# An RMS-norm gain applied once on VectorE ahead of the hi/lo split, in a twelve-stage fp32 network

### What does this kernel compute?

```python
def rmsnorm(x, w=None):
    xf = x.astype(jnp.float32)
    y = xf * lax.rsqrt(jnp.mean(xf * xf, axis=-1, keepdims=True) + EPS)
    if w is not None:
        y = y * w.astype(jnp.float32)
    return y.astype(x.dtype)

def swiglu(h, w_up, w_down):
    gate, up = jnp.split(h @ w_up, 2, axis=-1)
    return (jax.nn.silu(gate) * up) @ w_down

# first block, twice:   x += 0.5*swiglu(rmsnorm(x)); x += mixer(rmsnorm(x)); x += 0.5*swiglu(rmsnorm(x))
# second block:         x += rwkv(rmsnorm(x)); x += swiglu(rmsnorm(x))
#                       x += sparse(rmsnorm(x)); x += experts(rmsnorm(x))      (8 experts, 2 per token)
```

### Which lines change?

Before, the gain is an operand of both writers of the split: ScalarE writes `hi` as bank times gain, and VectorE writes `lo` as bank times gain minus `hi`, one 128x128 block at a time, since the gain of a block is one value per partition. After, VectorE first multiplies each bank of 128x512 by its four columns of gain, spread along the free axis, into `O` in SBUF (all four banks of the norm, one after the other); ScalarE copies the product to `hi` in one instruction of 128x512; then VectorE subtracts `hi` from the product, again 128x512 at a time. So a norm has four multiplications, four copies and four subtractions where it had sixteen copies and sixteen fused operations.

```diff
         def norm_vector(dve, n):
             for t in range(TT):
                 rstd_vector(dve, n, t)
                 dve.tensor_scalar(O[:, t, :], X[:, t, :], rstd[:, t:t + 1], None, ALU.mult) \
                    .then_inc(*norm.vector(f"norm {n} xn {t}"))
-            for t, q in places(KT, range(TT)):
-                dve.wait_ge(*after(f"norm {n} hi {t} {q}"))
-                src = bank(f"norm {n} turn {t} {q}")
-                for k in range(4):
-                    at = normed(t, q, k)
-                    dve.scalar_tensor_tensor(hT_lo[at], src[:, k * P:(k + 1) * P], gain_of(n)[:, q + k:q + k + 1], hT_hi[at].bitcast(F32),
-                                             ALU.mult, ALU.subtract).then_inc(*norm.vector(f"norm {n} hT {t} {q}"))
-                marks[f"used norm {n} turn {t} {q}"] = marks[f"norm {n} hT {t} {q}"]
+            turn_vector(dve, f"norm {n}", norm, KT, columns[:, KT * NETWORK[n][1]:KT * (NETWORK[n][1] + 1)])
 
         def norm_turned_scalar(act, n):
-            for t, q in places(KT, range(TT)):
-                act.wait_ge(*after(f"norm {n} turn {t} {q}"))
-                src = bank(f"norm {n} turn {t} {q}")
-                for k in range(4):
-                    act.activation(hT_hi[normed(t, q, k)], src[:, k * P:(k + 1) * P], ACT.Copy, scale=gain_of(n)[:, q + k:q + k + 1]) \
-                       .then_inc(*norm.scalar(f"norm {n} hi {t} {q}"))
+            turn_scalar(act, f"norm {n}", norm, KT, gained_=True)
...
-        def turn_vector(dve, name, stage, tiles, ts=range(TT)):
+        def turn_vector(dve, name, stage, tiles, gain=None, ts=range(TT)):
+            if gain is not None:
+                for t, q in places(tiles, ts):
+                    dve.wait_ge(*after(f"{name} turn {t} {q}"))
+                    src, (_, whole) = four(bank(f"{name} turn {t} {q}")), turned(t, q)
+                    dve.tensor_tensor(whole, src, wide(gain[:, q:q + 4], P), ALU.mult).then_inc(*stage.vector(f"used {name} turn {t} {q}"))
             for t, q in places(tiles, ts):
                 dve.wait_ge(*after(f"{name} hi {t} {q}"))
-                at, _ = turned(t, q)
-                dve.tensor_tensor(hT_lo[at], four(bank(f"{name} turn {t} {q}")), hT_hi[at].bitcast(F32), ALU.subtract) \
-                   .then_inc(*stage.vector(f"{name} hT {t} {q}"))
-                marks[f"used {name} turn {t} {q}"] = marks[f"{name} hT {t} {q}"]
-
-        def turn_scalar(act, name, stage, tiles, ts=range(TT)):
+                at, whole = turned(t, q)
+                src = four(bank(f"{name} turn {t} {q}")) if gain is None else whole
+                dve.tensor_tensor(hT_lo[at], src, hT_hi[at].bitcast(F32), ALU.subtract).then_inc(*stage.vector(f"{name} hT {t} {q}"))
+                if gain is None:
+                    marks[f"used {name} turn {t} {q}"] = marks[f"{name} hT {t} {q}"]
+
+        def turn_scalar(act, name, stage, tiles, ts=range(TT), gained_=False):
             for t, q in places(tiles, ts):
-                act.wait_ge(*after(f"{name} turn {t} {q}"))
-                act.activation(hT_hi[turned(t, q)[0]], four(bank(f"{name} turn {t} {q}")), ACT.Copy).then_inc(*stage.scalar(f"{name} hi {t} {q}"))
+                at, whole = turned(t, q)
+                if gained_:
+                    act.wait_ge(*after(f"used {name} turn {t} {q}"))
+                else:
+                    act.wait_ge(*after(f"{name} turn {t} {q}"))
+                src = whole if gained_ else four(bank(f"{name} turn {t} {q}"))
+                act.activation(hT_hi[at], src, ACT.Copy).then_inc(*stage.scalar(f"{name} hi {t} {q}"))
```

More of the change, by code:

```diff
@@ L310, in rstd_vector @@
             dve.wait_ge(*norm.vector.so_far())
[L312 to L318, removed]
         def norm_vector(dve, n):
```

### What does the profiler show before the change?

How to read it: one execution, slowest core, us unless ns; L and a number is a source line. 1 busy time by engine, 2 the same in 40 slices (tenths; PEclk the granted TensorE clock), 3 DMA queues, 4 the chain that set the end, 5 groups by cost and what they waited for, 6 DMA issues and landing times.

```text
span 2438.8 us, 38785 instructions
## 1 busy us (share of the span) xinstructions
PE 2143.1 (88%) x14460; PEld 2001.9 (82%) x14460; DVE 1519.5 (62%) x2044; ACT 1081.1 (44%) x1605; POOL 679.4 (28%) x275
## 2 busy tenths in 40 slices
PE   6999987999999977999867879999867888979787
PEld 6998977999899966999857878999867877868686
DVE  4556855555555575555574355555754886868686
ACT  4344534443444435434532134435443655646464
POOL 2222221232223311222202222323200443434343
PEclk9999988999999988999978779999987999989899
DMA  7554402555455423555410025554412775767574
GB/s 300 192 194 138 168 14 104 171 182 190 158 195 182 164 78 104 173 189 194 151 52 1 1 78 172 182 189 163 175 44 88 270 277 184 285 225 286 202 291 164
DMA packets 73268, 400.68 MB, mean 164 GB/s; under 512 B 8240, under 2 KB 8368, under 8 KB 41136
## 3 DMA queue, kind: packets, MB, share of 16 engines
q1 hardware_dynamic: 72704, 397.22, 46.9%
q10 hardware_dynamic: 432, 1.57, 0.2%
HBM read 397.71 MB, written 1.05 MB: 164 GB/s over the span
## 4 chain that ended last, share of the span: by engine, by line
PE 71%; DVE 17%; issue 5%; ACT 3%; DMA 3%; DVEq 0%; POOL 0%; SPq 0%; ACTq 0%; PEld 0%; PEldq 0%
PE psum L288 20%; PE psum L289 20%; PE psum L290 19%; DVE w_lo L272 6%; DMA ring<-in_stream 3%; PE psum L700 1%; PE psum L708 1%; DVE hT_lo L330 1%; PE psum L713 1%; PE psum L2137 1%; ACT w_hi L265 1%; PE psum L2150 1%; PE psum L352 1%; DVE act_hi L2414 1%; DVE O L943 1%
## 5 line engine op out<-in xcount | busy, mean ns | idle before, releaser
L272 DVE TENSOR_TENSOR w_lo<-ring,w_hi 128x1024 fp32r<-128x1024 f32 x496 | 864.0, 1768 | 430.1 <-ACT w_hi L265 428.9
L278 POOL TENSOR_TENSOR w_lo<-ring,w_hi 128x1024 fp32r<-128x1024 f32 x248 | 631.3, 2546 | 1541.3 <-ACT w_hi L265 1541.3
L265 ACT ACTIVATE w_hi<-ring 128x1024 fp32r<-128x1024 f32 x744 | 737.9, 1053 | 439.8 <-PE psum L290 254.5
L288 PE MATMUL psum<-hT_hi,w_hi 128*128 128x256 f32 x2096 | 590.0, 281 | 19.7 <-DVE hT_lo L330 13.1
L289 PE MATMUL psum<-hT_lo,w_hi 128*128 128x256 f32 x2096 | 588.9, 281 | 0.0
L290 PE MATMUL psum<-hT_hi,w_lo 128*128 128x256 f32 x2096 | 588.8, 281 | 0.0
L288 PE MATMUL psum<-w_hi,hT_hi 128*128 128x256 f32 (+1 forms) x1216 | 394.9, 325 | 54.7 <-issue 26.7
L288 PEld LDWEIGHTS psum<-hT_hi,w_hi 128*128 128x128 f32 x2096 | 398.4, 190 | 26.1 <-issue 19.6
L289 PEld LDWEIGHTS psum<-hT_lo,w_hi 128*128 128x128 f32 x2096 | 398.5, 190 | 3.9
L290 PEld LDWEIGHTS psum<-hT_hi,w_lo 128*128 128x128 f32 x2096 | 398.5, 190 | 0.0
L289 PE MATMUL psum<-w_lo,hT_hi 128*128 128x256 f32 (+1 forms) x1216 | 378.4, 311 | 0.0
(11 more groups left out here) (440 smaller groups left out, 1992.8 us busy)
## 6 DMA issues: line engine op xcount, KB each, us to landing
ring<-in_stream SPq DMA_DIRECT2D x248, 1024.0 KB, 5.1
ring<-in_stream SPq DMA_DIRECT2D x248, 512.0 KB, 4.3
tables<-in_tables SPq DMA_DIRECT2D x1, 2517.0 KB, 20.4
gain_row<-in_gains ACTq DMA_DIRECT2D x3, 512.0 KB, 3.7
rows<-in_rows SPq DMA_DIRECT2D x1, 1288.0 KB, 23.1
X<-in_x SPq DMA_DIRECT2D x1, 1024.0 KB, 5.0
result<-X SPq DMA_DIRECT2D x2, 512.0 KB, 2.7
columns<-in_columns SPq DMA_DIRECT2D x1, 993.0 KB, 15.1
```

The costliest lines, as they stand in the source:

```text
L265: act.activation(part(w_hi, g, i), ring[:, k, i * PART:(i + 1) * PART], ACT.Copy) \
L272: dve.tensor_tensor(part(w_lo, g, i), ring[:, k, i * PART:(i + 1) * PART], part(w_hi, g, i).bitcast(F32), ALU.subtract) \
L278: pool.tensor_tensor(part(w_lo, g, 2), ring[:, k, 2 * PART:STEP], part(w_hi, g, 2).bitcast(F32), ALU.subtract) \
L288: pe.matmul(out_, w[0], x[0], start=first, stop=False, skip_group_check=True)
```

### What were the times without the change?

| what | before |
|---|---|
| median of 3 executions | 2440.55 us (2440.51 to 2444.12) |
| profiled execution, its own time | 2440.55 us |
| its span in the profile | 2438.8 us |
| TensorE busy | 2143.1 us (88%) |
| VectorE busy | 1519.5 us (62%) |
| ScalarE busy | 1081.1 us (44%) |
| chain that ended last, shares | TensorE 71%, VectorE 17%, issue 5%, ScalarE 3%, DMA 3% |
| L339, `hT_hi`, ScalarE, 160 instructions of 128x128 | 414 ns median alone, 4.23 us for the 16 of a norm |
| L330, `hT_lo`, VectorE, 160 instructions of 128x128 | 343 ns median alone |

### What happened to the run time?

New time over old: 1.0055, so slower.

| what | after |
|---|---|
| median of 5 executions | 2454.4 us (2448.54 to 2455.49) |
| kernel before beside it, median of 5 | 2440.55 us (2437.74 to 2444.12) |
| ratio to before, 95% interval | 1.0055 (1.0041 to 1.007) |
| span of the profiled execution | 2453.1 us |

The change made the kernel slower by 13.85 us by the medians, 0.55% by the ratio. Three further executions of the kernel after, which are not in this median, took 2456.01 to 2458.72 us.

The account below looks back on a forecast made before the run. The prediction took TensorE's path to run through VectorE's queue at the ten norms. Delays of 3.6 + 0.4 + 4.2, about 8 us, were taken as 7, giving 2447.5 us, range 2442 to 2453.

Parts of the forecast that it names:

- VectorE, not ScalarE, sets the norm's end: At the ten norms TensorE waits for VectorE's lo half, 1.99 us in the ffn at 614 us; ScalarE is ahead.
- The price of an instruction of 128x512: VectorE at the norms: a further 128x512 instruction in a row costs about 0.605 us, eight about 4.9 us.
- Six stages: Five ffns and delta wait for the third quarter: some 0.5 us later each, up to 0.75, together about 3.6 us.
- Attention, rwkv and sparse: First matmul needs only the first quarter, whose subtraction stands behind all four multiplications: 1.4 us later, three times, 4.2 us.
- moe loses 0.4 us: The norm of moe, whose first matmul waits for the last quarter, loses some 0.4 us.
- The sum 3.6 + 0.4 + 4.2: Whole kernel: the six stages, moe, and attention with rwkv and sparse add up to about 8 us of slowdown.
- Later waits may hide some: After the norms: later waits may hide part of the about 8 us, so 7 us was taken.
- later starts taken up by other waits: Rival: waits for weights or activations end when they do now, leaving about 2441 us; chance of within 0.2%: 0.26.

Follow-up runs that it names:

- the mixed order: Kernel after, a norm's multiplications and subtractions interleaved (two multiplications, subtraction, multiplication, two subtractions, multiplication, subtraction) instead of four then four: 2447.57 us, ratio to before 1.0028.

### Why was the prediction wrong: a second cause, outside the norms?

The main cause of the slowdown is what was forecast: VectorE's queue at the ten norms. All four multiplications stand ahead of the first subtraction, so the lo half that the first matmul waits for comes later. Summed over the ten norms, TensorE's first matmul was 8.51 us later after the change, and with nothing but the order of these eight instructions altered the norms won back 6.22 us and the kernel took 2447.57 us in place of 2454.4. The second cause, which the forecast had not seen, is a stall of VectorE of 4.60 us in the moe stage: the change shifted VectorE's later code, and without that shift the stall is gone.

The forecast was 2447.5 us, in a range of 2442 to 2453, and 2454.4 was measured. Point by point:

- **VectorE, not ScalarE, sets the norm's end: right.** In the ffn at 614 us TensorE started right behind the subtraction of the third quarter.
- **The price of an instruction of 128x512, 0.605 us each in a row: right.** Four subtractions took 2.49 us, 0.62 each.
- **Six stages lose 0.5 to 0.75 us each, 3.6 in sum: right in the sum.** They lost 0.64 to 0.71 in the five ffns and 0.33 in delta, 3.79 in sum. Two of these entries are uncertain by some 0.4: with the same executed work as before and only unexecuted instructions added, delta took 6.08 us in place of 6.53 and the ffn at 614 us 6.02 in place of 6.41, and against that profile the ten norms are 9.34 us longer and not 8.51.
- **Attention, rwkv and sparse lose 1.4 us each, 4.2 in sum: right.** They lost 1.67, 1.55 and 1.21, 4.43 in sum. In attention the first matmul started 3.59 us after the first multiplication began, where it had been 1.28 us after the first fused block.
- **moe loses 0.4 us: right**, it lost 0.29.
- **The sum 3.6 + 0.4 + 4.2, about 8 us, holds the norms alone: this step failed.** The forecast took only the executed work into account and put everything outside the norms at nothing without a reason, but the change also took 80 instructions out of VectorE's code. The arm of the branch that VectorE jumps into for the experts moved with them, and VectorE stood still for 4.60 us between two equal instructions that it had run back to back before. TensorE, which waits for their result, waited 10.44 us in place of 5.74.
- **"Later waits may hide some": did not come true.** 7 us was taken where the terms summed to 8; the norms gave 8.51. Nor were the later starts taken up by other waits, which would have left about 2441 us.

That the place of the code makes the gap was shown from both sides. With 80 instructions that are never executed put into the other arm, so that the taken arm lies where it lay before the change, the gap vanished and the kernel took 2450.55 us. With 48 such instructions in the kernel before the change, a gap of 3.13 us appeared between the same two instructions, and the time rose from 2439.7 to 2445.29 us. With the gap (after the change, in the other order of the eight instructions, with the 48 instructions) the moe stage behind its first matmul was longer than before the change by 5.55, 8.08 and 2.66 us; with the arm moved back it was within 0.03 us of the time before, and with the arm moved back and the other order together 0.89 longer. (The 8.08 us are 3.65 more than the gap of that kernel, without a named cause.) That contention with the weight loads issued in that stretch makes the gap by itself is ruled out: those loads are issued in the same stretch with the gap and without it. That they lengthen it is not ruled out: in the kernel after, from 1880.62 to 1885.22 us, the queue of the weight loads filled 100% of the DMA engines' time.

The Trainium skill, page "Runtime: NRT & Kernel Launch", section "Instruction fetch mechanics", says that a taken branch whose target is not in the engine's current window of code makes the engine wait for a fetch. The traces agree in part. The jump itself shows no wait, in any of the kernels: VectorE's work goes on across it, and it is taken that the sequencer jumps while the weight splitting, 4.62 us of it after the change, is still in VectorE's queue. The gap comes behind the arm's first two executed instructions. The two places of the arm at which it shows, 80 instructions earlier and 48 later than in the kernel before the change, are 128 instructions apart. That fits code fetched in blocks of 128 instructions: an arm that begins just ahead of the end of its block needs the next block at once. The same section of that page of the Trainium skill gives refills of 16 KiB as 256 instructions. The packets of the smaller fetch queue, whose number fell from 34 to 32 with the change while the larger queue kept its 98, are about 8 KB here (0.26 MB in 32), which at that size is 128; the places and the packets of these runs thus speak for blocks of half the size that this section of the Trainium skill names.

The times of these packets agree with a second fetch behind the first. In all six kernels two of them move while VectorE splits the weights, and two more 4.4 to 6.1 us behind those. In the three kernels with the gap the second two fall into it, and VectorE goes on 1.3 to 1.5 us after the later of them ends; a further packet follows 2.8 to 3.1 us after VectorE goes on. In the three without the gap VectorE has made both tiles before the second two move, and no further packet follows for 30 us. Which packet belongs to which engine the traces do not say, so this last step is inferred.

Two points stay open. The gap and the norms make 13.1 of the 14.3 us between the two profiled spans; the rest, about 1 us in the moe stage, has no named cause. And the stage bodies differ by up to 1.7 us between profiles; they sum to 0.2 us here, but that may be luck, since between two profiles of the same executed work, the kernel before and the same with 48 unexecuted instructions, they sum to 2.8 us. The cause is read for one of them, the ffn behind delta: 1.57 us longer after the change, but 1.78 us longer too with the 48 unexecuted instructions alone. The granted clock of TensorE accounts for that one. The stretch from 430 to 436 us, in the kernel before, the kernel after, and the kernel before with the unexecuted instructions (length; busy time and count of TensorE, its weight loads, VectorE, ScalarE and GpSimd; the clock as a share of 2.4 GHz; DMA share and GB/s):

```profile
430.00:436.00 6.00, 5.87 (x50) 5.91 (x51) 3.28 (x6) 3.02 (x3) 0.00 (x0) 1.00 0.26 56
```

```profile
430.00:436.00 6.00, 5.82 (x36) 5.85 (x37) 2.90 (x4) 2.07 (x2) 0.00 (x0) 0.72 0.33 93
```

```profile
430.00:436.00 6.00, 6.00 (x41) 6.00 (x40) 2.81 (x5) 2.57 (x3) 0.00 (x0) 0.72 0.33 101
```

The clock was 1.00 in the first profile, and 0.72 in the other two, a mean of stretches at 2.4 and at 1.2 GHz (from 431 to 433 us it was 1.00, 0.50 and 0.50); 0.28 of 6 us is 1.7 us of full speed. Just ahead of the stretch TensorE had waited 2.48 us in the first profile and in the third, and 3.19 us in the second, so the wait alone does not tell the first from the third. A single pair of profiles would have put this stage down to the change.

### What carries over to other kernels?

Where one engine serves both steps of a chain, put the second step of the first piece as early in its queue as its input allows: here all firsts and then all seconds, against the mixed order, cost 1.4 to 1.7 us wherever the consumer needed only one piece. Where it needs the last piece, as in the moe stage, the mixed order cost 1.16 us more than the other. After any change that adds or removes instructions, look in the trace for gaps with no releaser behind jumps, since code far from the change has moved, and judge the change with the placement put back by instructions that never run. Here that splits 13.85 us into some 10 us that belong to the change and some 4 that come of the shift of code.

### What was not expected of the hardware?

VectorE stood still between two neighbouring instructions of straight code, for 4.60, 4.43 and 3.13 us in three kernels, and whether it did was set by where that code lies behind a jump; in the three kernels with the arm at the other place the two instructions ran without a gap.
